# Moving the pool projections of a hybrid decoder block one scan stage later

### Which function is being tuned?

```python
def pool_branch(u, w_group, scale):
    for gi, w in enumerate((2, 4, 8, 16)):     # four groups of 256 channels
        ug = uf[:, :, gi]
        csum = jnp.cumsum(ug, axis=1)
        shifted = jnp.pad(csum, ((0, 0), (w, 0), (0, 0)))[:, :seq]
        outs.append((csum - shifted) / count - ug)
    pooled = jnp.stack(outs, axis=2)
    mixed = jnp.einsum("bsgi,gio->bsgo", pooled, w_group)   # 256x256 for each group
    return mixed.reshape(bsz, seq, POOL_WIDTH) * scale

x = x + (g_ssd * y_ssd + g_pool * y_pool) @ w_mix_out
```

### What was edited?

Each PO(c) moves one place back: PO(0) from stage 1 of the last head group to stage 2, PO(1) from stage 2 to stage 3, PO(2) from stage 3 to behind the first quarter's GS tiles; PO(3) stays behind the first quarter's GP tiles. ScalarE's reading of the PO banks moves along, and the DMA of the last pooling weights is issued behind the loads of the turned y.

```diff
--- before.py
+++ after.py
@@ -95,9 +95,12 @@
         for c in range(CH):
             order += fillers(g, c)
     for q in range(4):
-        order += [("GS", q, 0), ("GS", q, 1), ("GP", q, 0), ("GP", q, 1)]
+        order += [("GS", q, 0), ("GS", q, 1)]
         if q == 0:
-            order += [("PO", GR - 1, 0), ("PO", GR - 1, 1)]
+            order += [("PO", CH - 2, 0), ("PO", CH - 2, 1)]
+        order += [("GP", q, 0), ("GP", q, 1)]
+        if q == 0:
+            order += [("PO", CH - 1, 0), ("PO", CH - 1, 1)]
         order += [("SO", q, 0), ("SO", q, 1)]
     order += [("MO", c, h) for c in range(CH) for h in range(2)]
     return order
@@ -109,7 +112,7 @@
         n = g + 1
         return ([("X", n, 0), ("X", n, 1), ("X", n, 2)], [("X", n, 3), ("B", n), ("C", n)],
                 [("Z", n, cc, 0) for cc in range(CH)], [("Z", n, cc, 1) for cc in range(CH)])[c]
-    return [("U", c, 0), ("U", c, 1)] + ([("PO", c - 1, 0), ("PO", c - 1, 1)] if c else [])
+    return [("U", c, 0), ("U", c, 1)] + ([("PO", c - 2, 0), ("PO", c - 2, 1)] if c >= 2 else [])
 
 
 def transpose_order():
@@ -638,12 +641,12 @@
                 elif chunk == ("GP", 0):
                     pool_weights(2)
                 elif chunk == ("SO", 0, 0):
-                    pool_weights(3)
                     sp.wait_ge(y_done, GR * CH)
                     sp.wait_ge(y_spilled, 16 * (GR - 1))
                     for g in range(GR - 1):
                         sp.dma_start(yT_raw[:, 4 * g:4 * g + 4, :].rearrange("p k t -> p (k t)"), yT_rows[g]
                                      ).then_inc(yT_loaded[g], 16)
+                    pool_weights(3)
             wait_proj(sp, ("SO", 3, 1))
             sp.dma_start(fgain[:, :], ffn_norm_g[0].partition_broadcast(P)).then_inc(x_again, 16)
 
@@ -1093,6 +1096,9 @@
                     act.wait_ge(y_done, GR * CH)
                     turned_y(0)
                 gates("GS", q, 1)
+                if q == 0:
+                    wait_proj(act, ("PO", CH - 2, 1))
+                    pool_out(("PO", CH - 2, 1))
                 mix_high(MIXN[("SO", q, 0)])
                 if q == 0:
                     turned_y(1)
@@ -1102,8 +1108,8 @@
                     turned_y(3)
                 gates("GP", q, 1)
                 if q == 0:
-                    wait_proj(act, ("PO", GR - 1, 1))
-                    pool_out(("PO", GR - 1, 1))
+                    wait_proj(act, ("PO", CH - 1, 1))
+                    pool_out(("PO", CH - 1, 1))
                 mix_high(MIXN[("SO", q, 1)])
                 if q < 3:
                     mix_high(MIXN[("GS", q + 1)])
@@ -2007,14 +2013,16 @@
                 project(("GS", q, 0))
                 project(("GS", q, 1))
                 if q == 0:
+                    project(("PO", CH - 2, 0))
+                    project(("PO", CH - 2, 1))
                     for cc in range(CH):
                         pe.wait_ge(yn_done, 4 * (GR - 1) + 1 + cc)
                         turned(("y", GR - 1, cc), [zs[(GR - 1) % 2][:, cc, j * P:j * P + P] for j in range(4)])
                 for key in (("GP", q, 0), ("GP", q, 1)):
                     project(key)
                 if q == 0:
-                    project(("PO", GR - 1, 0))
-                    project(("PO", GR - 1, 1))
+                    project(("PO", CH - 1, 0))
+                    project(("PO", CH - 1, 1))
                     pe.wait_ge(yT_low, GR)
                 for i in range(2):
                     wh, wl = columns(("SO", q, i), 0, P)
```

### What does the profiler show before the change?

The page is one execution under the profiler, slowest core; times in us unless marked ns, Lnnn a source line. Parts: engine busy times, 40 slices in busy tenths (PEclk is TensorE's granted clock), DMA queues, the critical chain, the costliest instruction groups (busy, mean ns, idle before and its releaser), DMA issues.

```text
span 1840.3 us, 25523 instructions
## 1 busy us (share of the span) xinstructions
PE 1794.9 (98%) x8997; PEld 1487.5 (81%) x8997; DVE 1409.4 (77%) x1027; ACT 1180.3 (64%) x936; POOL 581.5 (32%) x326
## 2 busy tenths in 40 slices
PE   7999999999999799999999999999999999999998
PEld 6888888678889778888888888888888888888876
DVE  4576676563334489989989989999999999999974
ACT  4655465342223367777777777777777777777775
POOL 5223324530000232342352352353353353353100
PEclk9999999999999899999999999999999999999999
DMA  6433443342337179999999999999999999999951
GB/s 186 126 103 104 115 126 98 115 127 85 102 115 287 69 272 375 378 367 382 381 371 375 384 377 377 385 379 369 388 378 376 386 379 372 383 374 369 385 198 46
DMA packets 151816, 504.49 MB, mean 274 GB/s; under 512 B 13706, under 2 KB 74258, under 8 KB 118132
## 3 DMA queue, kind: packets, MB, share of 16 engines
q1 hardware_dynamic: 141652, 478.49, 69.7%
q0 software_dynamic: 10064, 25.23, 5.8%
q10 hardware_dynamic: 48, 0.07, 0.0%
HBM read 489.60 MB, written 22.25 MB: 278 GB/s over the span
## 4 chain that ended last, share of the span: by engine, by line
PE 86%; DVE 4%; POOL 3%; ACT 3%; issue 2%; DMA 1%; another core or an unknown queue 0%; POOLq 0%; DVEq 0%; SPq 0%; ACTq 0%
PE gu_ps L2114 25%; PE dn_ps L2129 12%; PE gu_ps L2118 12%; PE gu_ps L1882 7%; PE gu_ps L1883 7%; PE gu_ps L1884 7%; PE dn_ps L2135 6%; PE et_ps L2100 2%; PE dn_ps L2285 1%; PE gu_ps L2285 1%; ACT w_hi L913 1%; PE gu_ps L1904 1%; PE gu_ps L2189 1%; POOL win L816 1%; POOL dx L802 1%
## 5 line engine op out<-in xcount | busy, mean ns | idle before, releaser
L1698 DVE TENSOR_TENSOR split_l<-ring,split_h 128x2048 fp32r<-128x2048 f32 x384 | 868.0, 2287 | 90.1 <-ACT split_h L1179 86.4
L1179 ACT ACTIVATE split_h<-ring 128x2048 fp32r<-128x2048 f32 x384 | 730.2, 1915 | 147.7 <-PE gu_ps L2118 114.3
L2114 PE MATMUL gu_ps<-split_h,xgT_h 128*128 128x512 f32 x992 | 273.7, 398 | 0.4 <-DVE xgT_l L1704 0.4
L2114 PE MATMUL gu_ps<-split_h,xgT_l 128*128 128x512 f32 x992 | 266.9, 391 | 0.0
L2118 PE MATMUL gu_ps<-split_l,xgT_h 128*128 128x512 f32 x992 | 266.3, 390 | 0.0
L829 POOL COPY icur<-slots 96x1 int32 (+1 forms) x31 | 58.6, 1891 | 585.0 <-PE et_ps L2100 585.0
L832 POOL DMA_INDIRECT xg<-h_rows,icur x31 | 225.0, 7260 | 27.2 <-POOL icur L829 27.2
L2114 PEld LDWEIGHTS gu_ps<-split_h,xgT_l 128*128 128x128 f32 x992 | 186.7, 188 | 40.2
L2118 PEld LDWEIGHTS gu_ps<-split_l,xgT_h 128*128 128x128 f32 x992 | 186.7, 188 | 40.1
L2114 PEld LDWEIGHTS gu_ps<-split_h,xgT_h 128*128 128x128 f32 x992 | 182.0, 188 | 42.6 <-issue 7.7
L1358 DVE TENSOR_TENSOR w_lo<-w_raw,w_hi 128x2048 fp32r<-128x2048 f32 (+1 forms) x45 | 102.8, 2284 | 143.2 <-ACT w_hi L913 130.7
(11 more groups left out here) (358 smaller groups left out, 2708.5 us busy)
## 6 DMA issues: line engine op xcount, KB each, us to landing
ring<-in_w_gate_up SPq DMA_DIRECT2D x256, 1024.0 KB, 7.4
ring<-in_w_down SPq DMA_DIRECT2D x128, 1024.0 KB, 8.6
w_raw<-in_w_in SPq DMA_DIRECT2D x28, 1024.0 KB, 5.9
arow<-acum_rows POOLq DMA_DIRECT2D x16, 512.0 KB, 6.6
w_raw<-in_w_ssd_out SPq DMA_DIRECT2D x8, 1024.0 KB, 5.9
w_raw<-in_w_in SPq DMA_DIRECT2D x9, 512.0 KB, 6.6
w_raw<-in_w_mix_out SPq DMA_DIRECT2D x4, 1024.0 KB, 8.8
wpg<-in_w_ple_gate SPq DMA_DIRECT2D x2, 2048.0 KB, 19.3
```

The source lines that it names most:

```text
L1179: a.activation(split_h[s % SPLIT][:, :], ring[s % RING][:, :], ACT.Copy).then_inc(hi_done, 1)
L1698: v.tensor_tensor(split_l[s % SPLIT][:, :], ring[s % RING][:, :], split_h[s % SPLIT][:, :].bitcast(F32), ALU.subtract).then_inc(lo_done, 1)
L2114: t.matmul(gu_ps[:, b * 512:b * 512 + 512], x[:, k, :], split_h[s][:, b * 512:b * 512 + 512], start=False, stop=False)
```

### What were the times without the change?

| | |
|---|---|
| time, median of 3 (range) | 1833.12 us (1830.39 to 1833.66) |
| profiled execution: time, span | 1842.02 us, 1840.3 us |
| busy over the span | TensorE 1794.9 us (98%), VectorE 1409.4 (77%), ScalarE 1180.3 (64%), GpSimd 581.5 (32%) |
| last head group: VectorE's pooling means | 326 to 390 us |
| first quarter's gate and SO tiles | 387 us on |
| TensorE busy from 440 to 470 us, and from 500 to 530 us | 30.00 of 30.00 us in both |

### Did it help?

New time over old: 1.0032, so close to no change.

The changed kernel took 1839.29 us (median of 10 runs, 1834.66 to 1839.74) against 1832.39 us (1828.42 to 1836.66) for the kernel before in the same 10 rounds: a ratio of 1.0032 with a 95% interval of 1.0022 to 1.0043, or 4.0 to 7.9 us slower (0.3%).

A forecast was written before the change was run, and what follows sets the result against it. It took TensorE, nearly without pause, and its waits for U(c,1)'s PSUM bank behind GpSimd's and VectorE's loop as the bound. PO(2)'s 3.76 us plus perhaps 0.4 made 3.8 to 4.2 us of delay: 1837.0 us, range 1833.5 to 1840.5.

The forecast's parts named there:

- The lead would be lost in stage 2: Last scan group, stage 2: TensorE reaches PO at about 354.1, stands about 6.8 us for U(2,1)'s copy, resumes at 362.87.
- TensorE would then go on as before, and stage 3 would keep its times: Last scan group after the stage 2 wait: TensorE continues at 362.87 as before; stage 3 runs with the same times.
- PO(2) would cost 3.76 us behind the GS tiles and perhaps 0.4 us for a bank: Behind the first GS tiles: an extra PO pair, 1.88 + 1.88 = 3.76 us, perhaps 0.4 us for GS(0,1)'s bank.
- The rival: Stages 1 to 3: waits of 2.62, 0.45, 0.92 us vanish, 3.99 us, giving 1829.1 us; chance of over 0.2% faster 0.08.
- The delay would reach the end, and the later weight loads would have time to spare: After the GS tiles: TensorE busy throughout, so all 3.8 to 4.2 us reach the end; later weight loads have time.

### Why the forecast had the right side and was a little small

The main cause: in the last scan stage TensorE waits for the PSUM bank of U(3,1), a tile of the pooling branch's input, and one pair of PO tiles (the product of one pooled channel group) that it did ahead of this wait now stands behind it. TensorE's work is unchanged, but the lead that it gains by leaving PO out of stage 1 is spent standing still in stage 2, and the pair that comes behind the first gate tiles (GS) fills 398.45 to 402.71 us, 4.26 us, before TensorE turns the last y. From the scan products of stage 0 to the first SO product it was 89.65 us before and is 94.77 us after. 0.82 of these 5.12 us is a slower TensorE clock; the other 4.30 are, within 0.04, that pair with its wait for a bank.

- The lead would be lost in stage 2. Right: TensorE reached PO(0) at 354.30 us (forecast 354.1) and stood for 6.79 us (forecast 6.8), until ScalarE had copied U(2,1) out of the PSUM bank that the second half of PO(0) needs. GpSimd's and VectorE's loop, on which that copy hangs, kept its times: 362.32 us instead of 362.21, in a span that is shifted by 0.1 us.
- TensorE would then go on as before, and stage 3 would keep its times. This is the step that failed, by a term left out: behind the 6.79 us wait the granted clock was 0.50 (the 1.2 GHz level), the half tile took 3.67 us instead of 1.98, and the scan products of stage 3 came at 384.91 us instead of 383.94. Of the 1.68 us that this cost in stage 2, 0.87 were left in stage 3, for there TensorE had the copy of U(3,1) to wait for in any case, which came at 382.44 us instead of 381.47. With the wait of stage 2 filled with idle products the half tile took 1.98 us again and the stretch shortened by 0.82 us. The forecast of 3.8 to 4.2 us lacked this; by the ratio of the times it was 5.9 us (4.0 to 7.9).
- PO(2) would cost 3.76 us behind the GS tiles and perhaps 0.4 us for a bank. The size was right: 4.26 us, with a wait of 0.56. That wait hung on a transfer: ScalarE read the gate GS(0,1) out of the bank only behind its conversion of the turned y, whose DMA landed at about 398.4 us. But the reason was only half of it. With PO(2) alone moved, and PO(0) and PO(1) in their old places, TensorE came to PO(2) early and stood 3.93 us for the GS bank, which ScalarE reads behind its root for the last y; that kernel took 1.0021 (1.0009 to 1.0034) of the time before. With PO(0) and PO(1) alone moved, two pairs stood in stage 3, where ScalarE's copy of U(3,1) holds TensorE, and it took 1.0034 (1.0021 to 1.0046). The stretch was 4.67 and 5.49 us longer than before: either part alone puts a pair behind a hold-up, and the two together (5.12) cost no more than one.
- The rival, that the three waits for the bank of U(c,1) (2.62, 0.45 and 0.92 us) vanish and the kernel gains 3.99 us, needed no other wait for the bank to take their place; one of 6.79 us did. With two PSUM banks of their own for the PO tiles there was none: the changed order then took 88.12 us for the stretch and the old order 88.33, and whole runs 0.9995 (0.9984 to 1.0006) and 0.9992 (0.9981 to 1.0002) of the time before. So the later place costs its 5.12 us through the shared banks and the order in which ScalarE empties them, not by itself. The gain stayed small, since the last y then holds TensorE for 2.69 to 2.88 us.
- The delay would reach the end, and the later weight loads would have time to spare. Right as far as the trace shows: TensorE was busy in 140.00 of 140.00 us behind the stretch, and none of its waits in the stretch hangs on a load of weights.

What stays open: the medians differ by 6.9 us (1839.29 against 1832.39) and the stretch by 5.12. The interval holds both, and no run was made to tell whether the routing and the experts add to it. From the first SO product to the end of the span the changed kernel took 1412.6 us, and the five traces of the experiments took 1410.8 to 1416.5, so single executions scatter there by more than the 1.8 us in question.

### What carries over to other kernels?

Work that TensorE does while it would stand anyway is free only as long as its buffer can be written then. Before moving a tile, find which engine frees its PSUM bank and when, and count the work behind the last such point, not the sum of the waits. The Trainium skill, page "Perfetto Trace Analysis", section "Matmuls", advises that independent matmul groups rotate through different PSUM banks so that the emptying of one overlaps the products of the next; here the old and the new places differed by 0.21 us with two further banks for the moved tiles and by 5.12 us without. Two moves that each put work behind a hold-up need not add (4.67 and 5.49 us alone, 5.12 together), so test each alone before giving either the blame.

### What did the runs show of the hardware that was not expected?

A single wait of 6.79 us on TensorE was followed by 3.43 us at a granted clock of 0.50 and cost 0.82 us beyond the wait. A wait of 3.93 us, for the GS bank with PO(2) alone moved, was followed by 5.30 us at a mean of 0.68, and the PO pair behind it took 5.37 us instead of the 3.59 of a pair at full clock without a wait. Its first half took 3.65 us and its second 1.88 again. Most of this was hidden: the bank for the second half came free only at 400.59 us, and the half began at 401.03, so the clock cost some 0.4 us there by our estimate. The half tile behind a wait of 2.59 us in the same run kept its 1.98 us. But with banks of their own for PO, a wait of 2.69 us for the last y, 1.14 us of work and a wait of 0.74 us were followed by 3.21 us at 0.51 in the changed order, and 2.88, 1.09 and 0.79 us by 3.81 us at 0.56 in the old one. These rows give no length of a single wait from which on the clock falls.

```profile
397.50:402.80 5.30, 5.26 (x9) 2.19 (x10) 0.00 (x0) 2.40 (x2) 0.00 (x0) 0.68 0.91 383
```

That is the stretch by windows of the run with PO(2) alone moved; the granted clock is the third value from the end. The other surprise is the 9.09 us pause of VectorE in the routing of the profiled execution before, between two instructions that follow each other in program order; it is absent from the six other traces, and its cause is not known. It is longer than the 7.0 us by which the span before (1840.3 us) exceeds that of the slower, changed kernel (1833.3), so spans of single executions are no measure of a change of this size.
